# The second order's Hyena filters: decays multiplied on GpSimd from ACT's copies, instead of on VectorE out of PSUM

## The edit

The multiplication by the decays stays on DVE for order 0. For order 1, ACT copies each quarter out of PSUM without the decay (`plain_filter`, two instructions of 128 x 512 for each q, counted by a new semaphore kf_fc), and POOL multiplies each copy by DEC in SBUF, in place (two instructions for each q, counted by kf_fp). The first batch of spectra now waits for DVE's four pieces and ACT's four; the third and fourth also wait for POOL. The load of DEC is counted by the same semaphore as that of WF.

```diff
@@ POOL
+                    for q in range(4):
+                        pool.wait_ge(kf_fc, 4 * l + q + 1)
+                        odd = (FS1A, FS1B)[q // 2][:, q % 2, :]
+                        pool.tensor_tensor(FS1[:, q, :], FS1[:, q, :], DEC[:, q, :], ALU.mult)
+                        pool.tensor_tensor(odd, odd, DEC[:, q, :], ALU.mult).then_inc(kf_fp, 1)
...
-                    pool.wait_ge(kf_fd, 8 * l + 8)
+                    pool.wait_ge(kf_fp, 4 * l + 4)
@@ PE
                     if o == 0:
-                        pe.wait_ge(kf_fd, 8 * L + 8)
+                        pe.wait_ge(kf_fd, 4 * L + 4)
+                        pe.wait_ge(kf_fc, 4 * L + 4)
                     else:
                         pe.wait_ge(kf_ev, 8 * L + 2 + 2 * fc)
+                        pe.wait_ge(kf_fp, 4 * L + 4)
@@ ACT
+                def plain_filter(q):
+
+                    bank = (ACC[:, 0:2], MIX[:, 2:4], MIX[:, 0:2], ACC[:, 2:4])[q]
+                    act.wait_ge(kf_f, 8 * L + 4 + q + 1)
+                    act.activation(FS1[:, q, :], bank[:, 0, :], ACT.Copy)
+                    act.activation((FS1A, FS1B)[q // 2][:, q % 2, :], bank[:, 1, :], ACT.Copy).then_inc(kf_fc, 1)
...
+                for q in range(4):
+                    plain_filter(q)
                 act.wait_ge(dn_qe, 8 * L + 8)
                 keep_spectrum(0, 0)
@@ DVE
-                    else:
-                        v.tensor_tensor(FS1[:, q, :], bank[:, 0, :], DEC[:, q, :], ALU.mult)
-                        v.tensor_tensor((FS1A, FS1B)[q // 2][:, q % 2, :], bank[:, 1, :], DEC[:, q, :], ALU.mult).then_inc(kf_fd, 1)
...
-                for q in range(4):
-                    decayed_filters(1, q)
                 solve_blocks()
```

More of the change, by code:

```diff
@@ L701, in build @@
         x_back = sem("x_back")
-        kf_dec = sem("kf_dec")
         kf_w = sem("kf_w")
@@ L707, in build @@
         kf_fd = sem("kf_fd")
+        kf_fc = sem("kf_fc")
+        kf_fp = sem("kf_fp")
         kf_sp = sem("kf_sp")
@@ L987, in _ @@
                     wout = filters[l][:, 192:].rearrange("p (b o n) -> p b o n", b=2, o=2)
-                    pool.dma_start(DEC[:], decays).then_inc(kf_dec, 16)
+                    pool.dma_start(DEC[:], decays).then_inc(kf_w, 16)
                     for k in range(2):
@@ L991, in _ @@
                     pool.dma_start(WF[64:P, :, 0, :], wout[:, 1]).then_inc(kf_w, 16)
-                    pool.wait_ge(kf_w, 48 * (l + 1))
+                    pool.wait_ge(kf_w, 64 * (l + 1))
                     pool.tensor_tensor(WF[64:P, :, 0, :], WF[64:P, :, 0, :], grow[64:P].unsqueeze(1).to_broadcast([64, 2, S]), ALU.mult)\
@@ L1471, in filters_made @@
                     if o:
-                        pe.wait_ge(kf_fd, 8 * L + q + 1)
+                        pe.wait_ge(kf_fd, 4 * L + q + 1)
                     elif q < 2:
@@ L2962, in matrices, with decayed_filters @@
                     v.tensor_tensor(DT[:, h], DT[:, h], kq[:, :, 1, :].unsqueeze(1).to_broadcast([P, 2, TC, P]), ALU.mult).then_inc(dn_at, 1)
-                def decayed_filters(o, q):
+                def decayed_filters(q):
                     bank = (ACC[:, 0:2], MIX[:, 2:4], MIX[:, 0:2], ACC[:, 2:4])[q]
-                    v.wait_ge(kf_f, 8 * L + 4 * o + q + 1)
-                    if o == 0:
-                        v.tensor_tensor(FS0[:, :, q, :], bank, DEC[:, q:q + 1, :].to_broadcast([P, 2, S]), ALU.mult).then_inc(kf_fd, 1)
-                    else:
-                        v.tensor_tensor(FS1[:, q, :], bank[:, 0, :], DEC[:, q, :], ALU.mult)
-                        v.tensor_tensor((FS1A, FS1B)[q // 2][:, q % 2, :], bank[:, 1, :], DEC[:, q, :], ALU.mult).then_inc(kf_fd, 1)
+                    v.wait_ge(kf_f, 8 * L + q + 1)
+                    v.tensor_tensor(FS0[:, :, q, :], bank, DEC[:, q:q + 1, :].to_broadcast([P, 2, S]), ALU.mult).then_inc(kf_fd, 1)
                 def solve_blocks():
@@ L3052, in dve_delta @@
                 step(v.tensor_copy(GT[:, 10, 1], EL[:, 1, ::-1]))
-                v.wait_ge(kf_dec, 16 * (L + 1))
+                v.wait_ge(kf_w, 64 * (L + 1))
                 for q in range(4):
-                    decayed_filters(0, q)
-                for q in range(4):
-                    decayed_filters(1, q)
+                    decayed_filters(q)
                 solve_blocks()
```

## The computation

```python
filt = (hdn @ wout.astype(f32)).reshape(l, HY_DIRS, HY_ORDER, HY_WIDTH)
...
filt = filt * jnp.exp(-t * deltas)[:, None, None, :]
fwd, bwd = filt[:, 0], filt[:, 1]
...
return jnp.fft.rfft(two_sided, axis=0)
```

```python
sol = lax.linalg.triangular_solve(a_mat, rhs, left_side=True, lower=True,
                                  unit_diagonal=True)
```

## Where the time went without the edit

| | |
|---|---|
| median of 3 runs | 3823.34 us (3823.14 to 3827.43) |
| span of the profiled execution | 3823.0 us |
| PE busy | 3710.3 us, 97% |
| DVE busy | 2048.9 us, 54% |
| ACT busy | 1089.4 us, 28% |
| POOL busy | 69.4 us, 2% |

### Its profile

How to read it: one execution, slowest core, us unless ns; L and a number is a source line. 1 busy time by engine, 2 the same in 40 slices (tenths; PEclk the granted TensorE clock), 3 DMA queues, 4 the chain that set the end, 5 groups by cost and what they waited for, 6 DMA issues and landing times.

```text
span 3823.0 us, 43694 instructions
## 1 busy us (share of the span) xinstructions
PE 3710.3 (97%) x17964; PEld 3007.1 (79%) x17964; DVE 2048.9 (54%) x2527; ACT 1089.4 (28%) x1199; POOL 69.4 (2%) x80
## 2 busy tenths in 40 slices
PE   9999999989999999999999999999999998999998
PEld 8878888856778887888876678888888875778887
DVE  6564434563654445443766764434443766665443
ACT  3342222242432222222343222222222343322221
POOL 0000000000000000000110000000000102000000
PEclk9999999999999999999999999999999999999999
DMA  4212222110222222222412222222222413122221
GB/s 150 100 66 99 96 94 99 62 39 24 88 95 99 96 92 94 92 94 105 141 37 94 80 83 93 99 95 95 95 96 92 147 60 100 67 77 88 99 94 72
DMA packets 67766, 343.04 MB, mean 90 GB/s; under 512 B 23748, under 2 KB 23748, under 8 KB 32048
## 3 DMA queue, kind: packets, MB, share of 16 engines
q1 hardware_dynamic: 61872, 303.25, 22.4%
q0 software_dynamic: 5760, 37.86, 2.6%
HBM read 324.31 MB, written 16.78 MB: 89 GB/s over the span
## 4 chain that ended last, share of the span: by engine, by line
PE 88%; DVE 8%; ACT 2%; issue 1%; DMA 0%; SPq 0%; DVEq 0%; ACTq 0%
PE ACC L1003 26%; PE ACC L1004 25%; PE ACC L1005 25%; PE ACC L1669 1%; PE ACC L1497 1%; PE MIX L1497 1%; DVE WL L2340 1%; DVE PT L3172 0%; DVE PT L3170 0%; PE MIX L1724 0%; PE ACC L1411 0%; PE MIX L1462 0%; PE ACC L1010 0%; PE MIX L1423 0%; PE ACC L1657 0%
## 5 line engine op out<-in xcount | busy, mean ns | idle before, releaser
L1003 PE MATMUL ACC<-HH,WH 128*128 128x512 f32 (+1 forms) x3322 | 1305.6, 393 | 18.9 <-DVE X L2439 5.3
L1004 PE MATMUL ACC<-HL,WH 128*128 128x512 f32 (+1 forms) x3322 | 1290.4, 388 | 0.0
L1005 PE MATMUL ACC<-HH,WL 128*128 128x512 f32 (+1 forms) x3322 | 1290.4, 388 | 0.0
L2340 DVE TENSOR_TENSOR WL<-RAW,WH 128x2048 fp32r<-128x2048 f32 x291 | 667.4, 2293 | 445.7 <-ACT WH L1836 445.2
L1003 PEld LDWEIGHTS ACC<-HH,WH 128*128 128x128 f32 x3322 | 625.7, 188 | 165.0 <-issue 17.7
L1004 PEld LDWEIGHTS ACC<-HL,WH 128*128 128x128 f32 x3322 | 625.7, 188 | 130.3 <-issue 5.0
L1005 PEld LDWEIGHTS ACC<-HH,WL 128*128 128x128 f32 x3322 | 625.7, 188 | 128.5
L1836 ACT ACTIVATE WH<-RAW 128x2048 fp32r<-128x2048 f32 x291 | 554.7, 1907 | 599.3 <-PE ACC L1005 591.0
L2449 DVE TENSOR_TENSOR SG<-ACC,RS 128x512 f32<-128x512 f32 x132 | 91.3, 692 | 626.8 <-PE ACC L1005 626.6
L1005 PE MATMUL ACC<-HIDH,WL 128*128 128x512 f32 x1056 | 411.3, 389 | 0.0
L1004 PE MATMUL ACC<-HIDL,WH 128*128 128x512 f32 x1056 | 411.3, 389 | 0.0
(11 more groups left out here) (529 smaller groups left out, 2907.2 us busy)
## 6 DMA issues: line engine op xcount, KB each, us to landing
RAW<-wall SPq DMA_DIRECT2D x260, 1024.0 KB, 4.7
RAW<-wall SPq DMA_DIRECT2D x24, 768.0 KB, 4.1
KR<-spectra POOLq DMA_DIRECT2D x4, 2048.0 KB, 9.0
x_kept<-X POOLq DMA_DIRECT2D x2, 2048.0 KB, 6.8
FWK<-mats POOLq DMA_DIRECT2D x4, 1024.0 KB, 5.5
spectra<-SQ POOLq DMA_DIRECT2D x8, 512.0 KB, 3.0
spectra<-T POOLq DMA_DIRECT2D x8, 512.0 KB, 3.4
X<-x_kept POOLq DMA_DIRECT2D x2, 2048.0 KB, 14.5
```

The lines of the kernel that those rows point to most:

```text
L1003: pe.matmul(out_ap, wh, hh, start=first, stop=False)
L1004: pe.matmul(out_ap, wh, hl, start=False, stop=False)
L1005: return pe.matmul(out_ap, wl, hh, start=False, stop=last)
L2340: v.tensor_tensor(WL[n % 2][:], RAW[n % 2][:], WH[n % 2][:], ALU.subtract).then_inc(w_lo, 1)
```

## Forecast, written ahead of the run

PE's chain was taken as the bound (88%), with the solve beside it. The solve 3.3 us late, less 1.0 us of ACT's idle, gave 2 x 2.3 = 4.6 us on 3823.3: 3827.9 us, range 3822.7 to 3832.5.

## On the chip

The kernel needs nearly the same time, 0.15% more.

| | before | after |
|---|---|---|
| median of 20 runs each, us | 3824.89 (3817.56 to 3831.78) | 3830.05 (3821.94 to 3835.59) |
| ratio, 95% interval | | 1.0015 (1.0009 to 1.0021) |
| span of the profiled execution, us | 3823.0 | 3824.9 |
| POOL busy, us | 69.4 | 89.4 |
| DVE busy, us | 2048.9 | 2048.8 |

The changed kernel takes 0.15% more: 0.0015 x 3824.9 = 5.7 us, with an interval from 3.4 to 8.0. The forecast was +4.6 us, "within 0.2%". DVE lost 16 multiplications of 0.68 us, some 11 us, and yet is as busy as before: that alone says that something else on it became longer. The solve's 124 short instructions took 50.3 us instead of 42.6. What that cost is read from the chain that ended last. Where the earlier trace rows had DVE at 8%, it has now

The account below looks back on a forecast made before the run.

Parts of the forecast that it names:

- The bound, and the slack of 1.0 us: Delta stage: PE bounds; the solve may end 1.0 us later before PE hears of it, every further us counts.
- DVE's lost multiplications: DVE loses eight multiplications per stage; the solve can start only 1.2 us earlier, on a path that has slack already.
- ACT's copies and POOL's eight: Order 1's filters: ACT keeps up, PE starts spectra 0.2 to 0.3 us earlier; POOL ends about 2025.8, 9 us to spare.
- case B: Solve beside POOL: its copy is held as well and pushes POOL by 0.8 us; the solve is 3.6 us late.
- What POOL does to DVE: Solve beside POOL's last five multiplications: one DVE instruction passes in each gap; the solve ends 3.3 us later; chance 0.60.
- rival C: Solve beside POOL: POOL leaves no gap, the solve is 4.7 us late, 7.4 us in all, 3830.7; chance 0.20.
- rival D: Solve beside POOL: no holding at all, the solve is 1.2 us early, time 3822.8; chance 0.14.
- A (3.0): Solve beside POOL: its copy isn't held, four of 62 instructions pass during POOL's fifth to eighth; solve 3.0 us late.
- The transposes: Before `left`: they come 3.3 us later, both heads turned about 2061.4, level with the clock-keeping matmuls' end, adding nothing.
- The clock: PE's clock-keeping matmuls after a longer gap: taken as zero, up to 0.8 us per stage won or lost.

Follow-up runs that it names:

- first experiment: The changed kernel without POOL's eight multiplications, order 1's filters staying without their decays; 3824.07 us, ratio 0.9996 (0.9987 to 1.0005).

## Afterwards

### Why the prediction was right, and where it was not

**The bound, and the slack of 1.0 us: right.** The solve became 3.5 us late and PE's clock-keeping matmuls 2.4: ACT's idle of 1.00 us took up nearly all of the 1.1 between them. Taking the multiplications off GpSimd (first experiment) brought the old time back.

**DVE's lost multiplications: right.** The solve cannot start before the blocks land, and its 0.7 us without POOL's reads brought 0.2 on PE, that of the earlier spectra.

**ACT's copies and POOL's eight: right.** PE waited 1.27 us ahead of the spectra, where the earlier trace rows give 21.14 - 19.68 = 1.46, 0.2 earlier as forecast. POOL ended 12.4 us after F, forecast 2025.8 - 2014.0 = 11.8; the 0.8 us of its held fifth multiplication, which the forecast's case B named, is the difference. PE did not wait for it, nor did the transfers of the spectra.

**What POOL does to DVE: right in mechanism, close in size.** It was four instructions, one for each gap, and no single long wait (rival C), and not none (rival D). The forecast took the middle of A (3.0) and B (3.6); measured was 3.5 in both stages. The copy does hold POOL and is held, so B was the better choice, down to the 0.8 us by which it pushes POOL. In the second stage, where the blocks landed later, the copy started 0.3 us ahead of POOL's fifth and took only 1.23 us, but it pushed that multiplication to 2.10 all the same, and the solve ended at the same point.

The Trainium skill (SBUF — State Buffer, Who interferes with whom) says that an instruction with one input can use both ports of DVE and then excludes GpSimd too, and that whoever issues first blocks the other. The forecast had no row for this; the copy's 2.13 us against 1.05 and POOL's 2.10 against 1.27 now agree. The trace of the kernel before also has a milder case, right behind the first wait of the earlier trace rows, that the forecast leaves out. POOL multiplies a tile by a constant there (one input, 3.10 us from 1846.76). DVE's instruction of 0.75 us at 1847.26 took 1.41, and the next, at 1848.70, its usual 0.75 while POOL's still ran. So not every GpSimd instruction that reads SBUF holds DVE to its end.

**The transposes: "about level", not so.** They came 2.4 and 3.0 us later, not 3.3, as the transfer of the solution landed in 2.6 to 3.0 us and before in 3.5 to 3.9. The last of the four was through 2.0 and 1.1 us ahead of `left`, and they bound nothing, which the forecast also had as adding nothing. Part of that lead is the clock's: had the clock-keeping matmuls kept their 8.15 us, it would have been 0.9 and 0.1 us.

**The clock: the step that failed.** The sum took zero, between a gain and a loss of 0.8 us per stage. Of the two ends the loss was the right one, and larger: 9.22 - 8.15 = 1.07 us per stage in the trace, in all 2.1. The half-clock stretch was drawn out by about as much again, as that end had it (3.4 to 6.8 us), and PE slept through 1.1 us of it. With the 2.1 us the forecast's 2 x 2.3 becomes 6.7, and with the solve's 3.5 for 3.3, 7.1, against 7.0 in the traces. The earlier trace rows could not tell which: they begin at 2052, when the clock was already down. The rows ahead of them, in which the matmuls still had full clock, show that the half clock came 0.8 us after the matmuls had begun, and so that with a later start they could begin under it.

**The time.** 3827.9 was counted from a median of three runs, 3823.34. Over 20 runs the kernel before has 3824.89; from there the same +4.6 would be 3829.5, where 3830.05 was measured. That nearness does not speak for the zero: with an interval from 3.4 to 8.0 us the runs cannot tell 4.6 from 7.0, and only the traces show the clock's part. The range, and the chance of 0.80 for a change within 0.2%, stand: the ratio's interval reaches just to 1.0021.

### What to carry to other kernels

Work moved to GpSimd that reads SBUF can have a price on DVE that is counted ahead. Here it was as many DVE instructions with two SBUF inputs as GpSimd multiplications ran beside them, each stretched to the length of GpSimd's, and the copy beside them was held too. A chain of short dependent instructions is a bad neighbour (0.21 us became 1.2), and DVE's multiplications out of PSUM paid nothing, so in this kernel the place in DVE's order decided and not the amount of work. And before a wait that looks idle is removed, see which transfers it holds back.

### What the runs showed that was not expected

- The turns are strict: eight multiplications held four instructions, twelve held eight, in both stages, with neither engine passing twice in a row.
- POOL is held too, but not by all: beside the 0.2 us instructions its multiplications kept their 1.26 us, while the copy of 1.05 us stretched one to 2.10. Whether the copy's length or its kind makes the difference is not shown.
- A multiplication of GpSimd that reads one tile as both inputs takes 1.02 us, with two tiles 1.26. (It also writes into another tile, where the others write in place, so which of the two makes it shorter is open.)
- A clock-keeping stretch that is made gapless gives `left` up to 2.7 us, and the stage's end moved by anything from 2.5 us earlier to 3.5 later, mostly by under 0.7; the half clock came back behind it each time. What places it there stays open.
